# Window and context softmax pairs in turn, three banks for value products, one reciprocal per pair of items

### What is the reference?

```python
def dense_attention(q, k, v):                                  # context
    s = jnp.einsum('bqhd,bkhd->bhqk', q, k) * (q.shape[-1] ** -0.5)
    p = jax.nn.softmax(s, axis=-1).astype(v.dtype)
    return jnp.einsum('bhqk,bkhd->bqhd', p, v)
...
        # neighbourhood_attention, one row of the grid
        s_win = s_win.reshape(b, h, GRID_W, kh * kw) * scale + bias[None]
        s_ctx = jnp.einsum('bqhd,blhd->bhql', qr, k_ctx) * scale
        p = jax.nn.softmax(jnp.concatenate([s_win, s_ctx], axis=-1), axis=-1).astype(v.dtype)
...
    a_l = fourier_mix(u_l)
    b_l = neighbourhood_attention(q_l, k_l, v_l, k_c, v_c, rpb)
    y_lat = jnp.concatenate([a_l, b_l], axis=-1) @ w_out
    a_c = fourier_mix(u_c)
    b_c = dense_attention(q_c, k_c, v_c).reshape(h_ctx.shape[0], h_ctx.shape[1], NA_DIM)
    y_ctx = jnp.concatenate([a_c, b_c], axis=-1) @ w_out
```

### What does the change do?

The two kinds are merged into one sequence: a window pair, a context pair, a window pair and so on. A group of four items of one kind is then complete every second pair of its kind, and the group's bank is taken from three. The last Fourier bank is the third bank, and TensorE waits for its reader before the third group. On VectorE one reciprocal instruction takes the row sums of both items of a pair, and both scalings follow it; this also holds for the latent attention. For a single kind the order is unchanged.

```diff
         def o_bank(kind, g):
+            if kind in ("window", "context"):
+                return (lin[:, 2], lin[:, 3], pair[1][:, 1])[g % 3]
             return lin[:, 2] if kind == "banded" else lin[:, 2 + g % 2]
...
+        def items_in_turn(kinds):
+            if len(kinds) == 1:
+                return [(kinds[0], i) for i in softmax_items(kinds[0])]
+            pairs = [[(k, i) for i in softmax_items(k)] for k in kinds]
+            return [one for q in range(16) for one in pairs[q % 2][2 * (q // 2):2 * (q // 2) + 2]]
+        def groups_in_turn(kinds):
+            return [(kinds[g % len(kinds)], softmax_groups(kinds[g % len(kinds)])[g // len(kinds)]) for g in range(4 * len(kinds))]
+        def last_pair(kinds, g):
+            return 2 * g + 1 if len(kinds) == 1 else 4 * (g // 2) + 2 + g % 2
+        def group_of_pair(kinds, q):
+            return (q // 2, 2 * (q % 2)) if len(kinds) == 1 else (2 * (q // 4) + q % 2, 2 * (q // 2 % 2))
...
             # all three engines
-                items = [(k, i) for k in kinds for i in softmax_items(k)]
-                groups = [(k, i) for k in kinds for i in softmax_groups(k)]
+                items, groups = items_in_turn(kinds), groups_in_turn(kinds)
+                complete = {last_pair(kinds, g): g for g in range(len(groups))}
...
             # ScalarE
-                    if u >= 4 and u % 2 == 0:
-                        copy_values((u - 4) // 2)
+                    if u - 3 in complete:
+                        copy_values(complete[u - 3])
...
             # VectorE, normalise(t)
-                    dve.wait_ge(S("exp_ready"), n0 + t + 1)
-                    link(dve.reciprocal(inverse_sum(n0 + t), row_sum(n0 + t)))
+                    if t % 2 == 0:
+                        at = (n0 + t) % 8
+                        dve.wait_ge(S("exp_ready"), n0 + t + 2)
+                        link(dve.reciprocal(small[:, 452 + at:454 + at], small[:, 444 + at:446 + at]))
                     dve.tensor_scalar(p, p, inverse_sum(n0 + t), None, ALU.mult).then_inc(S("sums_applied"), 1)
...
-                    if u >= 5 and u % 2:
-                        low_part(groups, (u - 5) // 2, g0)
+                    if u - 4 in complete:
+                        low_part(groups, complete[u - 4], g0)
...
             # TensorE, value_products(m)
-                    depth = 1 if kind == "banded" else 2
-                    g = m // 4
+                    depth = {"banded": 1, "mla": 2}.get(kind, 3)
+                    g, first = group_of_pair(kinds, m // 2)
                     pe.wait_ge(S("turned_read"), n0 + m + 2)
-                    if m % 4 == 0 and g >= depth:
+                    if g == 2 and first == 0 and ahead_of_bank:
+                        ahead_of_bank()
+                    if first == 0 and g >= depth:
```

More of the change, by code:

```diff
@@ L1779, in copy_values @@
                     kind, (dv, hi, _) = groups[g]
-                    act.wait_ge(S("o_full"), (n0 + 4 * g) // 2 + 2)
+                    act.wait_ge(S("o_full"), n0 // 2 + last_pair(kinds, g) + 1)
                     if kind in EARLY:
@@ L1814, in softmaxes @@
                         behind_first()
-                    if u >= 4 and u % 2 == 0 and groups[(u - 4) // 2][0] not in EARLY:
-                        high_part(groups, (u - 4) // 2)
+                    if u - 3 in complete and groups[complete[u - 3]][0] not in EARLY:
+                        high_part(groups, complete[u - 3])
                 item[0] += N
@@ L3179, in _, with softmaxes @@
             NORM_OF = {"up0": "ffn0", "up1": "ffn1", "up2": "ffn2", "up3": "ffn3"}
-            def softmaxes(*kinds, beside=None, behind_first=None, ahead_of_turns=None):
-                items = [(k, i) for k in kinds for i in softmax_items(k)]
-                groups = [(k, i) for k in kinds for i in softmax_groups(k)]
+            def softmaxes(*kinds, beside=None, behind_first=None, ahead_of_turns=None, ahead_of_bank=None):
+                items, groups = items_in_turn(kinds), groups_in_turn(kinds)
+                complete = {last_pair(kinds, g): g for g in range(len(groups))}
                 N, n0, g0 = len(items), item[0], item[0] // 4
@@ L3209, in turn @@
                     pe.wait_ge(S("sums_applied" if kind in EARLY else "exp_ready"),
-                               applied_before[kind] + m % 16 + 1 if kind in EARLY else n0 + m + 1)
+                               n0 + m + 1)
                     if m >= depth:
@@ L3233, in value_products @@
                         turned = W(BUFFERS[kind][1], 3, 512)[:, (m + c) % 3]
-                        ins = pe.matmul(value_out(o_bank(kind, g), dv, (m + c) % 4), values[c][kt], turned[:, kt * P:(kt + 1) * P],
+                        ins = pe.matmul(value_out(o_bank(kind, g), dv, first + c), values[c][kt], turned[:, kt * P:(kt + 1) * P],
                                         start=kt == 0, stop=kt == K - 1)
@@ L3625, in _ @@
                         outer_transform(t - 1)
-                    panels("ab_out", TOK, values_of=softmaxes("window", "context", behind_first=last_transforms))
+                    panels("ab_out", TOK, values_of=softmaxes("window", "context", behind_first=last_transforms,
+                                                              ahead_of_bank=lambda: pe.wait_ge(S("dft_outer_read"), 8)))
                 if ph == "mla":
```

### What did one profiled run look like?

One profiled execution on the slowest core, in us unless ns is written; L12 is line 12 of the kernel. 1 busy time (PEld: TensorE's weight loads), 2 busy tenths in 40 slices (PEclk: granted clock), 3 DMA queues, 4 the chain that ended last, 5 costly groups with the idle time before them and its releaser, 6 DMA issues.

```text
span 2232.2 us, 35305 instructions
## 1 busy us (share of the span) xinstructions
PE 2207.0 (99%) x13726; PEld 1817.3 (81%) x13726; DVE 1658.6 (74%) x2875; ACT 649.4 (29%) x1297; POOL 5.4 (0%) x13
## 2 busy tenths in 40 slices
PE   8999999999999999999999999999999999999999
PEld 6888888886888888888888897798888999998327
DVE  5888888647677776688866667587998878876557
ACT  4000000226210100021010024455132576444766
POOL 0000000000000000000000000000000000000000
PEclk9999999999999999999999999999999999999999
DMA  7555554520154444435555533255555433335993
GB/s 290 179 165 173 167 180 162 195 76 12 58 177 146 146 139 151 135 127 174 169 169 181 170 122 114 76 168 189 187 194 170 161 105 105 125 108 224 365 347 144
DMA packets 91727, 359.64 MB, mean 161 GB/s; under 512 B 10176, under 2 KB 11456, under 8 KB 84176
## 3 DMA queue, kind: packets, MB, share of 16 engines
q1 hardware_dynamic: 90784, 351.42, 47.3%
q0 software_dynamic: 816, 6.51, 0.7%
HBM read 356.83 MB, written 1.05 MB: 160 GB/s over the span
## 4 chain that ended last, share of the span: by engine, by line
PE 91%; DVE 5%; ACT 2%; issue 2%; DMA 0%; SPq 0%; DVEq 0%; ACTq 0%
PE lin L2784 20%; PE lin L2786 19%; PE lin L2785 19%; PE lin L2797 6%; PE lin L2795 4%; PE lin L3472 3%; PE pair L3472 3%; PE pair L3202 2%; PE lin L3234 1%; PE lin L2803 1%; PE lin L2805 1%; PE lin L2804 1%; PE lin L2793 1%; PE lin L2990 1%; PE lin L2986 1%
## 5 line engine op out<-in xcount | busy, mean ns | idle before, releaser
L2784 PE MATMUL lin<-h_all,whi 128*128 128x512 f32 (+1 forms) x1616 | 580.8, 359 | 0.6 <-DVE wlo L2025 0.6
L2785 PE MATMUL lin<-h_all,whi 128*128 128x512 f32 (+1 forms) x1616 | 575.0, 356 | 0.0
L2786 PE MATMUL lin<-h_all,wlo 128*128 128x512 f32 (+1 forms) x1616 | 575.0, 356 | 0.0
L2025 DVE TENSOR_TENSOR wlo<-raw_all,whi 128x1024 fp32r<-128x1024 f32 (+2 forms) x429 | 513.2, 1196 | 33.8 <-ACT whi L1833 13.8
L2784 PEld LDWEIGHTS lin<-h_all,whi 128*128 128x128 f32 x1616 | 305.0, 189 | 47.6 <-issue 1.8
L2785 PEld LDWEIGHTS lin<-h_all,whi 128*128 128x128 f32 x1616 | 305.1, 189 | 43.3
L2786 PEld LDWEIGHTS lin<-h_all,wlo 128*128 128x128 f32 x1616 | 305.0, 189 | 43.3
L2024 DVE CAST whi<-raw_all 128x1024 fp32r<-128x1024 f32 (+1 forms) x324 | 217.6, 672 | 104.5 <-PE lin L2786 79.3
L2511 DVE CUSTOM_DVE_ANT_0 std_all<-raw_all,cond_rows 128x1024 f32<-128x1024 f32 x224 | 273.6, 1221 | 3.3
L2784 PE MATMUL lin<-a_all,whi 128*128 128x512 f32 (+1 forms) x716 | 253.9, 355 | 0.6 <-ACT work L1940 0.3
L2785 PE MATMUL lin<-a_all,whi 128*128 128x512 f32 (+1 forms) x716 | 252.4, 353 | 0.0
(11 more groups left out here) (536 smaller groups left out, 2985.1 us busy)
## 6 DMA issues: line engine op xcount, KB each, us to landing
raw_all<-w_up SPq DMA_DIRECT2D x176, 512.0 KB, 3.9
raw_all<-w_mod SPq DMA_DIRECT2D x128, 512.0 KB, 3.3
raw_all<-w_down SPq DMA_DIRECT2D x64, 512.0 KB, 3.7
split_pairs<-w_exp SPq DMA_DIRECT2D x22, 1024.0 KB, 7.5
work<-w_exp SPq DMA_DIRECT2D x16, 1024.0 KB, 7.2
raw_all<-w_down SPq DMA_DIRECT2D x32, 384.0 KB, 3.5
raw_all<-w_b_qk SPq DMA_DIRECT2D x24, 512.0 KB, 4.0
raw_all<-w_b_conv SPq DMA_DIRECT2D x24, 512.0 KB, 3.3
```

Source lines behind the costliest of these rows:

```text
L2025: dve.tensor_tensor(wlo[s][:, 0:n], r[:, 0:n], whi[s][:, 0:n].bitcast(F32), ALU.subtract)\
L2784: pe.matmul(out_, a, hi[n], start=start and n == 0, stop=False)
L2785: pe.matmul(out_, a, lo[n], start=False, stop=False)
L2786: ins = pe.matmul(out_, b, hi[n], start=False, stop=stop and n == len(cols) - 1)
```

### How long did it take before?

| what | us |
|---|---|
| median of three runs | 2232.11 |
| the profiled execution / its span in the profile | 2234.02 / 2232.2 |
| TensorE busy over the span | 2207.0 (99%) |
| VectorE busy over the span | 1658.6 (74%) |
| ScalarE busy over the span | 649.4 (29%) |
| TensorE busy in 515 to 520 us (window steps) | 5.00 of 5.00 |
| TensorE busy in 535 to 540 us (context steps) | 4.85 of 5.00 |
| scaling (L2386) of one window item / context item | 0.487 / 0.353 |
| TensorE's granted clock, 495 to 560 us | 1.00 |

### What happened to the run time?

The edit hardly moved the run time (+0.22%).

After the change the kernel takes 2237.80 us (median of 16 runs, 2235.80 to 2239.12), against 2233.07 us of the kernel before in the same comparison (16 runs, 2230.47 to 2234.59): 1.0022 times as long, 95% interval 1.0016 to 1.0028, or 4.7 us more.

The account below looks back on a forecast made before the run. The VectorE/ScalarE loop, lengthened by one scaling, was taken to bound the alternating steps: seven couples +4.4 us, a few tenths at the first mixer's end, about 0.4 in latent attention, sum about +5, so 2237.0 us, 8 in 10 between 2232.0 and 2240.5.

Parts of the forecast that it names:

- nothing later gives the time back: After the first mixer and the latent attention: no later part recovers the loss, a sum of about +5 us.
- The main cause: VectorE/ScalarE loop: the merged reciprocal waits for the second exponential, so the loop grows by one scaling; 0.16 us of VectorE saved.
- The window term: Window pair: loop grows about 0.47 us, the step from 518.69 to 519.16, against about 0.14 us slack.
- the sum of their separate paces: Window and context step in turn: 2.97 + 0.47 + 1.98 + 0.30 = 5.72 us, where they took 5.09.
- The rival of the forecast: TensorE alone sets the pace; alternation fills context-step gaps, some 0.2 us in each of eight; about 2230.5 us.
- The third bank: Value-product banks of window and context groups: the third bank removes no wait that binds.
- The ends: Last window group ends one pair before the output projection, a few tenths; the latent attention's end moves about 0.4 us.

### Why was the forecast right in sum and wrong in its split?

**The direction and the time.** The forecast was slower, 2237.0 us; measured were 2237.8 us, 4.7 us (0.22%) more than before. The forecast that nothing later gives the time back held too: the first mixer's attention grew by 5.26 us in the profile, and the whole span by 5.1 us. That the total came so close was in part luck: one term was too large, and one was left out.

**The main cause** is the one forecast: one reciprocal for both items of a pair waits for the second exponential, so the first item's scaling, which ran beside that exponential, moves behind it, into the loop maximum, exponentials, reciprocal, scalings, next maximum. Three runs show it. The merged reciprocal alone, put into the kernel before, took 2236.78 us, 3.8 us more. The changed kernel with a reciprocal per item took 2234.56 us, 3.2 us less than with the merged one. And with two single reciprocals of which the first merely waits for the second exponential it took 2238.73 us, 4.2 us more than where each waits for its own exponential alone: the wait costs, not the instruction. VectorE had 5.1 us less to do, and the kernel got slower, since VectorE idled 0.59 to 0.87 us ahead of a window pair's reciprocal, waiting for the second exponential.

**The size of that term was too large.** Forecast were 0.47 us for a window step, less 0.14 us by which VectorE's loop was early there (its slack), and 0.30 us for a context step: 0.63 us a couple of one window and one context step. Alone, the merged reciprocal brought a window step from 3.11 to 3.26 us and a context step from 1.98 to 2.24 us: 0.41 us. The window term was mis-sized: 0.47 us was the distance from the first scaling to the second reciprocal, which was waiting for the exponential then, whereas scalings with nothing between them start 0.40 us apart; and the slack was some 0.23 us.

**The step that was missing: alternation is not free.** The forecast put a window step and a context step in turn at the sum of their separate paces. With the alternation and its third bank alone a couple took 5.40 us instead of 5.09, and the kernel 2234.56 us, 1.6 us more than the kernel before on that chip (2232.96 us). The trace gives a reason: in order, TensorE makes the scores of the next pair, then the transposes of this one. A window pair's transposes wait for ScalarE's exponentials and its copy out of the transpose bank behind them. Between that pair's scores and its transposes TensorE now has context transposes and context scores (0.66 and 0.70 us) instead of window ones (1.09 and 1.13 us), so it idles 0.33 us there. The context products and the next window scores come only behind these transposes, so the next window maximum waits for its scores, 0.46 us. From a context maximum to that window maximum it is then 2.53 us, where a context step took 1.98, while from the window maximum to the next context maximum it is 2.87 us, less than the 3.11 us of a window step. That the copy is the binding one of these waits is read from the trace and was not tried by itself. In the change itself it was 3.27 us from window to context maximum, where the forecast had 2.97 + 0.47 = 3.44, and 2.52 us from context to window maximum, where it had 1.98 + 0.30 = 2.28: the loop over VectorE that it named set the pace of the first, and TensorE's order that of the second. The two parts add up: 0.41 + 0.31 = 0.72 us a couple, and 0.70 us was measured (5.09 to 5.79); from first scores to projection, 3.31 + 1.88 = 5.19 us against 5.26. The two errors, one term too large and one left out, nearly cancelled, which was luck.

**The rival of the forecast**, that TensorE alone sets the pace and alternation fills its gaps in the context steps (about 2230.5 us), is what the alternated order was to bring. It fell: even without the merged reciprocal the alternation took time. There was also less to fill than the 0.2 us a context step that it named: scores to transposes took 0.78 us there and 0.64 us where nothing waited, 0.14 us a step. The Trainium skill, Perfetto Trace Analysis, section on the optimization strategy, says of kernels whose most-contended engine changes that "performance may be improved by interleaving those regimes". Here TensorE is the busiest engine in both kinds of steps (5.00 us of 5.00 in window steps, 4.85 in context steps), and interleaving them took 1.6 us: laying a short step beside a long one shortened the work that covered the long chain of waits.

**The third bank.** The forecast said that it removes no wait that binds. That is true of the old order, whose trace shows none, but not of the new one, of which it was said: with two banks the changed kernel took 2240.55 us, 2.75 us more, with three waits of 1.27 us or more for a bank's reader. The forecast time did not suffer, as the change has the third bank. The same page of the Trainium skill, in the same section on the optimization strategy, takes the same gap repeated on an engine that should be saturated as a possible sign of too few buffers; for these 1.27 us gaps the trace agrees, while the repeated 0.69 us gap after the change comes from the order of work on VectorE.

**The ends.** At the end of the first mixer a few tenths were forecast; the last value products and the projection's first product moved from 0.59 to 0.94 us apart, 0.35 us. For the latent attention 0.4 us were forecast and none came: from its third scores to its projection 39.61 us before, 39.60 after. Its steps are TensorE's (5.59 us each), and VectorE's idle time ahead of a maximum only shrank from 2.69 to 2.30 us.

| kernel | window + context step, us | first scores to projection, us | median, us |
|---|---|---|---|
| before | 3.11 + 1.98 = 5.09 | 50.20 | 2232.96 |
| alternation and third bank alone | 5.40 | 52.08 | 2234.56 |
| merged reciprocal alone | 3.26 + 2.24 = 5.50 | 53.51 | 2236.78 |
| the change | 5.79 | 55.46 | 2237.80 |
| the change, two late single reciprocals | 5.94 | 56.96 | 2238.73 |

The row of the change is from its own comparison, with the kernel before at 2233.07 us; the other medians are from one comparison.

### What carries over to other kernels?

Merging two small instructions saves their time on the engine but makes the first wait for the second's input; before doing it, see in the timeline what the first one was running beside, and whether the loop it joins has slack. When two kinds of steps are put in turn, add up the new order anew: which long wait now stands behind which short piece of work. And a forecast whose sum is right should still be taken apart, one part of the change at a time: here two wrong terms made a right total.

### What was not expected of the hardware?

Two 512-column scalings of 0.49 us each take 0.88 us back to back and start 0.40 us apart, and the maximum behind them starts 0.40 us after the second; two of 256 columns (0.35 us each) take 0.61 to 0.62 us. Durations of single rows therefore overstate here what an extra instruction adds to a chain on VectorE: 0.40 and not 0.49 us for a window item, 0.26 and not 0.35 us for a context item.
